# The last key tile's products of a weighted stage, for all 16 heads at once, into a PSUM bank of their own

### What is the reference?

```
q, k, v, gate = jnp.split(xn @ w_in, 4, axis=-1)          # 16 heads of 128
z = einsum('bqhd,bkhd->bhqk', q, k) * scale
log_beta = log_sigmoid(z);  log_1m_beta = where(strict, log_sigmoid(-z), 0)
between = cumsum(log_1m_beta, reverse=True) - log_1m_beta
a = where(strict, exp(log_beta + between), 0)
o = einsum('bhqk,bkhd->bqhd', a, v)
x = x + (o * silu(gate)) @ w_out
```

### What was edited?

In `weighted_x` the loop over key tiles now runs t = 2, 1, 0 into banks 0 to 2 (27 matmuls). After it come three matmuls of 288 columns, the three split products of t = 3 for all 16 heads, into bank 7 (`BANK_LAST`), by a new helper `three`. `u_done` moves to the last of these. On DVE a new step `add_last(kt)` waits for the two ACT scalings and its own, then adds bank 7, times the gain, to the last 18 of every 72 columns of `u` (in place), and signals `u_whole`. `output_tiles` waits for `u_whole` in place of `u_act` and `u_dve`; the transposes into bank 7 and the first use of that bank get waits too.

```diff
--- before.py
+++ after.py
@@ -96,6 +96,7 @@
 BANK_O = 3
 BANK_G = 6
 BANK_GT = 7
+BANK_LAST = 7
 BANKS_OUT0 = (0, 4, 0, 4)
 BANKS_X1T = (5, 7, 5, 7)
 BANKS_OWN = (6, 4)
@@ -108,6 +109,7 @@
 RS_STEPS = 6
 X_TOKENS_AT, SQUARES_AT, HALVES_AT = 3, 3, 8
 WARM_UP = 16
+GATE_TRANSPOSED = 7
 
 
 def load_order():
@@ -260,7 +262,7 @@
         scored, z_read, softplus, sp_done = sem("scored"), sem("z_read"), sem("softplus"), sem("sp_done")
         sp_hi, sp_lo, s_done, d_done = sem("sp_hi"), sem("sp_lo"), sem("s_done"), sem("d_done")
         a_exp, a_hi, a_lo = sem("a_exp"), sem("a_hi"), sem("a_lo")
-        u_done, u_act, u_dve, v_done = sem("u_done"), sem("u_act"), sem("u_dve"), sem("v_done")
+        u_done, u_act, u_dve, u_whole, v_done = (sem(n) for n in ("u_done", "u_act", "u_dve", "u_whole", "v_done"))
         ng_done, ng_read, ng_silu = sem("ng_done"), sem("ng_read"), sem("ng_silu")
         gate_act, gate_t, gate_copied = sem("gate_act"), sem("gate_t"), sem("gate_copied")
         o_done, y_ready, y_hi, y_lo = sem("o_done"), sem("y_ready"), sem("y_hi"), sem("y_lo")
@@ -711,6 +713,14 @@
                 wait(dve, v_done, kt - 1)
                 nc.vector.tensor_scalar(u[:, kt % 2, columns], ps[:, BANK_U + c, 0:width], prm[:, G_AT + kt:G_AT + kt + 1], 1.0,
                                         ALU.mult, ALU.mult).then_inc(u_dve, 1)
+
+            def add_last(kt):
+
+                dve.wait_ge(u_act, 2 * kt + 2)
+                dve.wait_ge(u_dve, kt + 1)
+                to = by_head(u[:, kt % 2, :], HEADS)[:, :, Q - SPAN:Q]
+                nc.vector.scalar_tensor_tensor(to, by_head(ps[:, BANK_LAST, 0:HEADS * SPAN], HEADS), prm[:, G_AT + kt:G_AT + kt + 1], to,
+                                               ALU.mult, ALU.add).then_inc(u_whole, 1)
 
             def gate_copy(g):
                 dve.wait_ge(gate_t, g + 1)
@@ -796,6 +806,7 @@
 
                 w_low(HALVES * W_GATE + SPLITS + kt)
                 u_scale(kt, 1)
+                add_last(kt)
                 if kt == 8:
                     gate_copy(0)
             gate_copy(1)
@@ -972,6 +983,12 @@
                     last = nc.tensor.transpose(ps[:, bank, n * i:n * (i + 1)], a[0:n, P * i:P * (i + 1)], ident[0:n, 0:n])
                 last.then_inc(done, 1)
 
+            def three(to, sh, sl, mh, ml, start, stop):
+
+                nc.tensor.matmul(to, sh, mh, start=start, stop=False)
+                nc.tensor.matmul(to, sl, mh, start=False, stop=False)
+                return nc.tensor.matmul(to, sh, ml, start=False, stop=stop)
+
             def keep_warm(products):
 
                 for i in range(products):
@@ -1081,8 +1098,7 @@
             def gates_transposed(g):
                 pe.wait_ge(gate_act, g + 1)
                 wait(pe, gate_copied, g)
-                if g == 0:
-                    pe.wait_ge(ng_read, NATIVE_GATES)
+                pe.wait_ge(u_whole, (GATE_TRANSPOSED + 2, KT)[g])
                 transposes(BANK_GT, gate0, gate_t)
 
             def weighted_x(kt):
@@ -1093,26 +1109,31 @@
                     pe.wait_ge(xd_lo, TB)
                     pe.wait_ge(d_done, 2)
                     pe.wait_ge(a_lo, 1)
-                for t in reversed(range(TB)):
+                for t in reversed(range(TB - 1)):
                     if kt == 0 and t == 0:
                         pe.wait_ge(a_lo, 2)
                     xh, xl = x_tile(t, kt)
                     for product in range(3):
                         for c, (h0, h1) in enumerate(CHUNKS):
                             to = by_head(ps[:, BANK_U + c, 0:Q * (h1 - h0)], h1 - h0)[:, :, Q - SEEN[t]:Q]
-                            last = nc.tensor.matmul(to, xl if product == 1 else xh,
-                                                    by_head(a_[:, int(product == 2), z_columns(t, h0, h1)], h1 - h0),
-                                                    start=t == TB - 1 and product == 0, stop=t == 0 and product == 2, skip_group_check=True)
+                            nc.tensor.matmul(to, xl if product == 1 else xh, by_head(a_[:, int(product == 2), z_columns(t, h0, h1)], h1 - h0),
+                                             start=t == TB - 2 and product == 0, stop=t == 0 and product == 2, skip_group_check=True)
+
+                wait(pe, u_whole, kt)
+                if kt == 0:
+                    pe.wait_ge(ng_read, NATIVE_GATES)
+                if kt == GATE_TRANSPOSED + 2:
+                    pe.wait_ge(gate_copied, 1)
+                xh, xl = x_tile(TB - 1, kt)
+                last = three(ps[:, BANK_LAST, 0:HEADS * SPAN], xh, xl, *(a_[:, half, z_columns(TB - 1, 0, HEADS)] for half in range(2)), True, True)
                 last.then_inc(u_done, 1)
 
             def output_tiles(kt):
 
                 wait_landed(pe, ("v", kt, 0))
                 for c, (h0, h1) in enumerate(CHUNKS):
-                    if c == 1:
-                        pe.wait_ge(u_dve, kt + 1)
-                    else:
-                        pe.wait_ge(u_act, 2 * kt + 1 + c // 2)
+                    if c == 0:
+                        pe.wait_ge(u_whole, kt + 1)
                     for h in range(h0, h1):
                         last = nc.tensor.matmul(ps[:, BANK_O + c, Q * (h - h0):Q * (h - h0 + 1)], slot(("v", kt, 0))[:, P * h:P * (h + 1)],
                                                 u[:, kt % 2, Q * h:Q * (h + 1)], start=kt == 0 and h == h0, stop=kt == KT - 1,
@@ -1168,7 +1189,7 @@
             for kt in range(1, KT):
                 weighted_x(kt)
                 output_tiles(kt - 1)
-                if kt - 1 == 7:
+                if kt - 1 == GATE_TRANSPOSED:
                     gates_transposed(0)
             gates_transposed(1)
             output_tiles(KT - 1)
```

### What did one profiled run look like?

One profiled execution on the slowest core, in us unless ns is written; L12 is line 12 of the kernel. 1 busy time (PEld: TensorE's weight loads), 2 busy tenths in 40 slices (PEclk: granted clock), 3 DMA queues, 4 the chain that ended last, 5 costly groups with the idle time before them and its releaser, 6 DMA issues.

```text
span 654.1 us, 10291 instructions; the slowest of 8 cores (652.5 to 654.1 us)
## 1 busy us (share of the span) xinstructions
PE 630.5 (96%) x4462; PEld 560.8 (86%) x4462; DVE 332.0 (51%) x430; ACT 294.8 (45%) x354; POOL 1.2 (0%) x9
## 2 busy tenths in 40 slices
PE   6999999999999999999999999999999999999785
PEld 5656999999999999998999975679999999999553
DVE  4797433346464421211211278982565564644996
ACT  4764425555256431212212258772534444344674
POOL 0000000000000000000000000000000000000000
PEclk8899999999999999999999999999999999999899
DMA  8999999675339732678868499999999999999992
GB/s 245 335 342 339 323 313 298 174 215 175 120 121 320 272 125 69 212 236 265 291 217 276 154 304 340 343 345 344 332 335 339 338 346 339 328 343 335 344 334 102
DMA packets 30592, 178.67 MB, mean 273 GB/s; under 512 B 3212, under 2 KB 7436, under 8 KB 9996
## 3 DMA queue, kind: packets, MB, share of 16 engines
q1 hardware_dynamic: 30176, 177.29, 82.3%
q10 hardware_dynamic: 372, 0.73, 0.4%
HBM read 177.48 MB, written 0.52 MB: 272 GB/s over the span
## 4 chain that ended last, share of the span: by engine, by line
PE 75%; DMA 14%; DVE 6%; ACT 3%; SPq 1%; issue 1%; ACTq 0%; DVEq 0%
PE ps L952 14%; PE ps L1141 13%; PE ps L1103 12%; PE ps L1040 10%; DMA ring<-w_wide 8%; PE ps L1021 8%; PE ps L1117 8%; PE ps L965 7%; DMA late_ring<-w_wide 5%; DVE w_low L299 4%; PE ps L1068 2%; PE ps L1056 1%; ACT w_high L392 1%; SPq L356 1%; ACT softplus_sb L439 0%
## 5 line engine op out<-in xcount | busy, mean ns | idle before, releaser
L299 DVE TENSOR_TENSOR w_low<-ring,w_high 128x1024 fp32r<-128x1024 f32 x94 | 112.4, 1220 | 88.9 <-ACT w_high L392 88.8
L392 ACT CAST w_high<-ring 128x1024 fp32r<-128x1024 f32 x94 | 95.5, 1046 | 86.3 <-PE ps L952 40.0
L299 DVE TENSOR_TENSOR w_low<-late_ring,w_high 128x1024 fp32r<-128x1024 f32 x66 | 78.4, 1220 | 52.6 <-ACT w_high L392 52.5
L392 ACT CAST w_high<-late_ring 128x1024 fp32r<-128x1024 f32 x66 | 66.8, 1046 | 64.7 <-PE ps L965 35.2
L1103 PE MATMUL ps<-a,x_split 128*128 128x180 f32 (+7 forms) x576 | 79.4, 298 | 0.0
L1040 PE MATMUL ps<-qp,x_halves 128*128 128x288 f32 (+2 forms) x528 | 78.3, 297 | 0.0
L1103 PEld LDWEIGHTS ps<-a,x_split 128*128 128x128 f32 x576 | 77.0, 190 | 1.3 <-ACT u L470 0.3
L1117 PEld LDWEIGHTS ps<-u,ring 128*128 128x128 f32 x512 | 69.2, 191 | 3.0
L1040 PEld LDWEIGHTS ps<-qp,x_halves 128*128 128x128 f32 x528 | 69.1, 190 | 0.1
L1117 PE MATMUL ps<-u,ring 128*128 128x72 f32 x512 | 66.9, 266 | 0.0
L1021 PE MATMUL ps<-q_scaled,ring 128*128 128x72 f32 x512 | 62.8, 271 | 0.1
(11 more groups left out here) (124 smaller groups left out, 707.7 us busy)
## 6 DMA issues: line engine op xcount, KB each, us to landing
ring<-w_wide SPq DMA_DIRECT2D x47, 1024.0 KB, 15.3
late_ring<-w_wide SPq DMA_DIRECT2D x33, 1024.0 KB, 21.8
ring<-w_k SPq DMA_DIRECT2D x16, 1024.0 KB, 14.1
ring<-w_v SPq DMA_DIRECT2D x16, 1024.0 KB, 13.4
late_ring<-w_n SPq DMA_DIRECT2D x15, 1024.0 KB, 23.3
ring<-w_n SPq DMA_DIRECT2D x13, 1024.0 KB, 21.8
ring<-w_g SPq DMA_DIRECT2D x8, 1024.0 KB, 9.9
last_a<-w_wide SPq DMA_DIRECT2D x6, 1024.0 KB, 26.5
```

Source lines behind the costliest of these rows:

```text
L299: return engine.tensor_tensor(wl[:, n % SPLITS, :], raw_part(w, i), wh[:, n % SPLITS, :].bitcast(F32), ALU.subtract)
L392: nc.scalar.copy(wh[:, n % SPLITS, :], raw_part(w, i)).then_inc(w_hi, 1)
```

### How fast was the old version?

| | us |
|---|---|
| device time, median of 3 runs | 658.81 (658.0 to 658.82) |
| the profiled execution, device time | 655.8 |
| its span, slowest core (core 1) | 654.1 |
| spans of the 8 cores | 652.5 to 654.1 |

### What did the forecast say?

PE was taken to bound the weighted stage, starting the load stream that sets the end: 1.01 us saved less 0.43 spent is 0.58 a kt, 9.3 us over 16 kts, so 658.8 becomes 649.5 us; range 648.0 to 651.8.

### What happened to the run time?

Faster: a run takes 1.6% less time than it did.

| | before | changed |
|---|---|---|
| median, us | 658.82 (658.0 to 660.83, 5 runs) | 649.17 (648.37 to 650.7, 5 runs) |
| profiled execution, device time | 655.8 | 649.27 |
| spans of the 8 cores | 652.5 to 654.1 | 644.2 to 647.6 |

The changed kernel is 9.65 us faster, ratio 0.9842 (95% interval 0.983 to 0.9855). Forecast were 649.5 us, 9.3 less. One execution of `before_again` (702.64 us) and two of the kernel before in the last group (733.87 and 915.24 us) ran in a slower state of the chip, with a lower granted clock on some or all cores, and are in none of the times here.

A forecast was written before the change was run, and what follows sets the result against it.

The forecast's parts named there:

- PE alone bounds the stage, and its time counts one for one: Weighted stage: PE is busy 144.4 of 145.5 us, so its whole saving over 16 kts shortens the kernel.
- Nine loads less are 1.01 us: weighted_x on PE: dropping nine short products saves nine weight loads of 0.112 us, 1.01 us a kt.
- rival 1: weighted_x: the matmul starts are right, a 0.07 us stretch stays, net 0.49 a kt, 651.0 us; chance 0.11.
- Three wide products are 0.43 us: weighted_x on PE: the three new 288-column products cost 0.43 us a kt, as in the scores stage.
- the best of my bounds: weighted_x: three wide products at 0.41 us, net 0.60 a kt, 9.6 us saved over 16 kts.
- Rival 2: Wide products: columns alone count, three take 0.36 us, net 0.65 a kt, 648.4 us; chance 0.05.
- the gap by the Trainium skill: Wide products: N/2.4 + 2.5 ns per matmul, three 0.37 us, 10.2 us saved in all.
- The addition is hidden: DVE's addition takes 0.5 us a kt (0.45 to 0.62), and PE never waits for it.
- 3 us of cover at the first transposes: Waits of `gates_transposed(0)`: 3 us each before the addition could hold PE, so they cost nothing.
- The stream of loads starts at the end of the stage and sets the end: After the last `weighted_x`, an unbroken stream of loads starts at PE's word; its bytes set the end.
- The equal stretch of 280.8 us to the end: From the loads issued at `u_done` = 16 to the end: the same 280.8 us as before.
- Rivals 3 and 4: End of kernel: transfers already set the time, 658.8 us (0.04); weighted_x: same-bank products wait for each other, 660.9 us (0.03).

The follow-up runs named there:

- before_again: The kernel before, unchanged, run once more with a profile: 660.34 us.
- strided_moving: Changed kernel, but the three wide products read 18 of every 36 columns of t = 2's weights, not 288 adjacent ones of t = 3: 650.75 us.
- half_natives: Changed kernel, but the second layer's native projections use only the first half of the width, all loads kept: 643.88 us, ratio 0.9756.
- nine_narrow: Changed kernel, but the last key tile is again nine products of 108 and 90 columns: 659.47 us, ratio 1.0035.
- late_addition: Changed kernel, but with four sums over 1024 columns on DVE ahead of each addition, about 4.8 us later: 664.4 us, ratio 1.0073.

### Why was the prediction right, and where it was not?

**PE alone bounds the stage, and its time counts one for one.** Right: 9.8 us in the stage and 9.65, 9.4 and 10.1 in the medians of three comparisons, 6.3 and 6.4 for the tile left out.

**Nine loads less are 1.01 us.** Right, and of the two readings the one that I took. In the changed kernel t = 2 takes 0.98 us behind the 512-column product, at the pace of 0.11, and the stretch at the change from t = 3 to t = 2 has gone (rival 1 had it stay). With 0.61 us saved per step and 0.40 spent, 1.01 came free. The two rows that the pace was read from span t = 2 and the last load of t = 3, not all of t = 3; the trace has the same 0.112 back to its second load, at 301.70.

**Three wide products are 0.43 us.** The term that was mis-sized: they take 0.40, and 9.3 became 9.8, beyond the best of my bounds (0.41, and 9.6). I had called the scores' products "the same form". Their output is the same, but they read their moving columns in pieces of 18, and the new ones in one piece; `strided_moving` brings the higher cost back (0.45). The price was at hand: the 288-column products that I took as the lower bound only, and set apart because they change banks, are four heads of all 72 columns, one piece in the moving operand. From 116.43 to 117.49 eight of them take 0.132 us each, what the new ones take without changing banks. So the layout makes the difference, and the bank none. Rival 2 (0.36) and the gap by the Trainium skill (0.37) stay too low.

**The addition is hidden.** Right: no wait of PE for it, nothing gained without it beyond the scatter, 0.52 us for the 0.5 taken. Its cover was enough at the loop's steps even 5 us later, and at the end it was the 1.7 us forecast. What a broken cover would cost was wrong: I wrote one us for one, once. It was 8 us for 3.2 at the end, since PE fell to half its clock. I also had 3 us of cover at the first transposes without asking what an addition 5 us later would do there; it was 2 us of wait.

**The stream of loads starts at the end of the stage and sets the end.** Half right. It is the floor (`half_natives`), but up to 5 or 6 us of PE's own work stand above it in the second and third groups, and PE still decides on the supply 8 us after the point that I named. The forecast did not suffer, as both chains begin at the same moment. The equal stretch of 280.8 us to the end that I asked for was not seen; it was 280.2 to 282.9, where the kernel before had 279.6 to 280.7 beside it, and up to 284.7 in `before_again`. The measured time is within 0.3 us of the forecast although the saving in the stage was 0.5 us larger than summed; as the medians of three comparisons give 9.4 to 10.1 us, so close a hit is partly luck.

**Rivals 3 and 4** are out: the transfers took back nothing, and a succession into the same bank does not slow a product down, at 0.132 us each.

### What carries over to other kernels?

Where products are narrower than a weight load lasts (here 0.112 us; by an estimate some 240 columns, from 0.132 us at 288 and 0.165 at 360 in the same stage), their columns are free and their number is the price: gather them, even if another engine must then add the result, as long as that engine's step has a neighbour's whole step as cover. Weigh a break in PE's work not by its length but with the half clock behind it, above all where the loads wait for PE. When a price is taken from another place of the same kernel, compare both operands' layout and not the shape alone.

### What did the runs show of the hardware that I had not expected?

- A wait of 1.0 to 1.1 us in steady work left PE at 2.4 GHz on all 8 cores in eleven of twelve profiles, and in one (`nine_narrow`) let four of them fall to 1.2 GHz for 3.4 to 6.8 us (1.6 to 3.2 us lost). In `late_addition` two cores fell behind the wait of 1.4 us, six behind 2.0 us and all eight behind 3.2 us.
- The moving operand in pieces of 18 columns costs about 14% more than in one piece; the output in such pieces costs nothing.
- In every profile of the three groups the clock is granted at 0.81 in stretches right behind the weighted stage, in pairs of cores with equal stretches (in the first group not on cores 0 and 1), and in neither profile of the first comparison, with the same program. In the kernel before the stretch to the end is 3.8 us longer with them (283.9 for 280.1), though the last load lands no later (267.9 us behind the stage, for 269.6).
